# A mixture-of-experts block: gated values transposed by VectorE in 32x32 blocks, up products with one token group on all four strips

**Profile.** The page is one execution under the profiler, slowest core; times in us unless marked ns, Lnnn a source line. Parts: engine busy times, 40 slices in busy tenths (PEclk is TensorE's granted clock), DMA queues, the critical chain, the costliest instruction groups (busy, mean ns, idle before and its releaser), DMA issues.

```text
span 2043.5 us, 40941 instructions
## 1 busy us (share of the span) xinstructions
PE 1960.7 (96%) x18171; PEld 1213.8 (59%) x18171; DVE 737.0 (36%) x1419; ACT 576.5 (28%) x1062; POOL 27.5 (1%) x42
## 2 busy tenths in 40 slices
PE   6999999999899989999999999999999999999995
PEld 4786577875788647888886353534444453535343
DVE  4853665856664467666573000000000000000002
ACT  3232653445442364655353000100100000001001
POOL 1000000000000000000000000000000000000000
PEclk7989998999999998999998999999999999999997
DMA  9212521327542594456786999999999999999991
GB/s 337 73 47 102 206 84 55 119 102 284 188 168 83 191 344 166 165 186 191 200 302 264 343 406 400 394 409 385 417 379 415 384 410 393 403 402 392 409 362 71
DMA packets 179813, 543.05 MB, mean 266 GB/s; under 512 B 6778, under 2 KB 42257, under 8 KB 163132
## 3 DMA queue, kind: packets, MB, share of 16 engines
q1 hardware_dynamic: 175776, 528.63, 68.3%
q0 software_dynamic: 3104, 9.59, 1.3%
q10 hardware_dynamic: 764, 2.24, 0.3%
HBM read 535.19 MB, written 5.25 MB: 264 GB/s over the span
## 4 chain that ended last, share of the span: by engine, by line
PE 89%; DVE 5%; DMA 2%; ACT 2%; issue 1%; SPq 1%; POOL 0%; ACTq 0%; DVEq 0%; POOLq 0%; PEldq 0%
PE bank L757 83%; PE bank L795 2%; PE bank L1407 1%; DMA ring<-in_w_mod 1%; PE bank L866 1%; DVE ring_r L2112 1%; DMA ring<-in_ada_w 1%; DVE nmax L2149 1%; SPq L686 1%; PE bank L1070 1%; DVE H L2032 0%; DVE H_r L2041 0%; PE bank L827 0%; ACT ring_r L1583 0%; DVE scratch L1999 0%
## 5 line engine op out<-in xcount | busy, mean ns | idle before, releaser
L757 PE MATMUL bank<-scratch,modrow 128*32 128x384 f32 (+1 forms) x3840 | 358.3, 531 | 2.0 <-issue 2.0
L757 PE MATMUL bank<-H_r,ring_r 128*128 128x256 f32 (+2 forms) x1296 | 301.0, 314 | 1.4 <-ACT H_r L1494 1.4
L757 PE MATMUL bank<-scratch_r,ring_r 128*128 128x256 f32 (+2 forms) x1280 | 276.8, 343 | 6.3 <-ACT ring_r L1583 2.3
L757 PEld LDWEIGHTS bank<-scratch,modrow 128*32 128x32 f32 x3840 | 125.3, 110 | 224.5 <-issue 223.3
L757 PEld LDWEIGHTS bank<-scratch_r,ring_r 128*128 128x128 f32 (+1 forms) x1280 | 215.5, 194 | 37.0 <-issue 4.4
L757 PEld LDWEIGHTS bank<-H_r,ring_r 128*128 128x128 f32 (+1 forms) x1296 | 223.1, 189 | 18.5 <-ACT H_r L1494 1.3
L757 PE MATMUL bank<-ring,modrow 128*32 128x512 f32 (+1 forms) x2304 | 232.8, 557 | 0.0
L757 PE MATMUL bank<-ring,scratch 128*32 128x256 f32 (+1 forms) x4048 | 228.0, 380 | 0.0
L2573 DVE TENSOR_TENSOR H<-H,bank 128x512 f32<-128x512 f32 (+1 forms) x48 | 29.8, 621 | 483.6 <-PE bank L757 483.6
L757 PE MATMUL bank<-H_r,scratch_r 128*128 128x512 f32 x544 | 192.6, 399 | 0.9 <-DVE H_r L2052 0.5
L757 PE MATMUL bank<-scratch 128*32 128x256 f32 (+5 forms) x2160 | 190.7, 371 | 2.8 <-ACT scratch L1489 1.8
(11 more groups left out here) (249 smaller groups left out, 1715.7 us busy)
## 6 DMA issues: line engine op xcount, KB each, us to landing
ring<-in_moe_w SPq DMA_DIRECT2D x56, 2048.0 KB, 11.2
scratch<-in_moe_w SPq DMA_DIRECT2D x56, 1536.0 KB, 9.4
scratch<-in_moe_w SPq DMA_DIRECT2D x40, 2048.0 KB, 11.4
ring<-in_moe_w SPq DMA_DIRECT2D x40, 1536.0 KB, 10.3
ring<-in_ada_w SPq DMA_DIRECT2D x24, 2048.0 KB, 9.3
ring<-in_ff_w SPq DMA_DIRECT2D x14, 2048.0 KB, 7.8
ring<-in_w_mod SPq DMA_DIRECT2D x12, 2048.0 KB, 11.7
ring<-in_ff_w SPq DMA_DIRECT2D x8, 1792.0 KB, 8.4
```

The source lines that it names most:

```text
L757: m = nc.tensor.matmul(out_, w, x_, start=first, stop=last)
```

**Starting point.**

| what | before |
|---|---|
| median of 3 runs | 2037.84 us (2034.88 to 2044.91) |
| the profiled execution | 2045.29 us |
| its span on the core | 2043.5 us |
| TensorE busy in the span | 1960.7 us (96%) |
| VectorE, ScalarE busy | 737.0 us (36%), 576.5 us (28%) |
| chain of work that ended last, TensorE's share | 89% |
| bytes moved | 543.05 MB, mean 266 GB/s |

**Computes.**

```python
def swiglu(h, w1, w3, w2):
    return (jax.nn.silu(h @ w1) * (h @ w3)) @ w2

def moe_swiglu(h, router, w1, w3, w2):
    ...
    def expert_block(args):
        xe, e = args
        return swiglu(xe, w1[e], w3[e], w2[e])

    yb = lax.map(expert_block, (xb, block_e))
    y = jnp.zeros((T + 1, D), h.dtype).at[row_tok].add(yb.reshape(n_rows, D) * row_w[:, None])
    return y[:T]
```

**Patch.** In the up products every strip now holds the same token group. Strip `s` takes, of each tile of 128 weight columns, the 32 columns from `32 * s` on, so each strip still has a quarter of the chunk's columns. A bank then holds in partition `32 * s + token` the value of column `128 * c + 32 * s + i` at `32 * c + i`, and VectorE's transpose of 32x32 blocks turns the gated values into the layout that the down products want. TensorE's transposes and ScalarE's copies of them are gone, and with them the two semaphores between those engines; one semaphore counts VectorE's transposes.

```diff
-        HIDDEN_T = [view(M0 + 2048 + 1536 * i, GROUPS, (4, 3)[i], P) for i in range(2)]
+        HIDDEN_T = [view(M0 + 2048 + 1536 * i, GROUPS, (4, 3)[i] * P) for i in range(2)]
...
-                def up(b0, kind, st, taken, ready, before=lambda r: None, after=lambda q: None):
+                def up(b0, kind, st, taken, ready, before=lambda r: None):
...
-                                m = tiles(bank[b0 + r][:, 0:n], lambda g: HE[:, k, 32 * g:32 * g + 32],
-                                          HE[:, k, 32 * r:32 * r + 32], w[:, kl, :], n * r, n * GROUPS, k == 0, k == KT - 1)
+                                strips = w[:, kl, :].rearrange("p (c s i) -> p s c i", s=4, i=32)
+                                for strip in range(4):
+                                    m = product(bank[b0 + r][32 * strip:32 * strip + 32, 0:n],
+                                                HE[:, k, 32 * r:32 * r + 32], strips[:, strip, :, :], k == 0, k == KT - 1)
...
-                def turn_hidden(st):
-
-                    for r in range(GROUPS):
-                        pe.wait_ge(mult_done, j * 6 + (3 * st + r + 4))
-                        for i in range((4, 3)[st]):
-                            last = nc.tensor.transpose(bank[3 + r][:, P * i:P * i + P], HIDDEN[:, r, P * i:P * i + P], ident)
-                        last.then_inc(turned_ready, 1)
...
                     if q == 0:
-                        pe.wait_ge(turned_taken, j * 6 + (3 * st + 6))
+                        pe.wait_ge(turned, j * 6 + (3 * st + 6))
...
                         def part(g):
-                            return turned[:, q, i, 32 * g:32 * g + 32] if q < GROUPS else turned[:, g, i, SLOTS:P]
+                            return hidden[:, g, 32 * (rows * q + i):32 * (rows * q + i) + 32]
...
-                up(0, "w1", 1, silu_done, silu_bank, after=lambda q: turn_hidden(0) if q == 1 else None)
+                up(0, "w1", 1, silu_done, silu_bank)
...
-                up(3, "w3", 1, turned_taken, mult_bank)
+                up(3, "w3", 1, mult_done, mult_bank)
                 down(0, 2)
-                turn_hidden(1)
                 down(0, 3)
...
-                def turned(st):
-
-                    for r in range(GROUPS):
-                        act.wait_ge(turned_ready, j * 6 + (3 * st + r + 4))
-                        nc.scalar.activation(HIDDEN_T[st][:, r, :, :],
-                                             bank[3 + r][:, 0:WIDE[st]].rearrange("p (i s) -> p i s", s=P),
-                                             ACT.Copy).then_inc(turned_taken, 1)
...
-                        dve.wait_ge(turned_ready, j * 6 + (3 * st + r + 1))
+                        dve.wait_ge(turned, j * 6 + (3 * st + r + 1))
                         v.tensor_tensor(HIDDEN[:, r, 0:WIDE[st]], SIL[:, r, 0:WIDE[st]], bank[3 + r][:, 0:WIDE[st]],
                                         ALU.mult).then_inc(mult_done, 1)
+                        dve.wait_ge(mult_done, j * 6 + (3 * st + r + 4))
+                        v.transpose(HIDDEN_T[st][:, r, :], HIDDEN[:, r, 0:WIDE[st]]).then_inc(turned, 1)
```

More of the change, by code:

```diff
@@ L393, in build @@
         mult_done = sem("mult_done")
-        turned_ready = sem("turned_ready")
-        turned_taken = sem("turned_taken")
+        turned = sem("turned")
         tokens_ready = sem("tokens_ready")
@@ L1356, in _ @@
             pe.wait_ge(wide_taken, 4)
-            for primed in (silu_done, turned_ready, turned_taken, down_taken):
+            for primed in (silu_done, turned, down_taken):
                 pe.sem_inc(primed, 3)
@@ L1399, in up @@
                             release.append(weights_used[s])
-                        after(q)
-                def turn_hidden(st):
-                    for r in range(GROUPS):
-                        pe.wait_ge(mult_done, j * 6 + (3 * st + r + 4))
-                        for i in range((4, 3)[st]):
-                            last = nc.tensor.transpose(bank[3 + r][:, P * i:P * i + P], HIDDEN[:, r, P * i:P * i + P], ident)
-                        last.then_inc(turned_ready, 1)
                 def turn_tokens():
@@ L1424, in down @@
                     rows = (4, 3)[st]
-                    turned = HIDDEN_T[st]
+                    hidden = HIDDEN_T[st]
                     if q == 0:
-                        pe.wait_ge(turned_taken, j * 6 + (3 * st + 6))
+                        pe.wait_ge(turned, j * 6 + (3 * st + 6))
                     for i in range(rows):
@@ L1442, in expert_pass @@
                 pe.wait_ge(pick_ready, j + 3)
-                pe.wait_ge(turned_taken, j * 6 + 3)
+                pe.wait_ge(mult_done, j * 6 + 3)
                 pe.wait_ge(select_taken, j + 1)
                 select(5)
-                up(3, "w3", 0, turned_taken, mult_bank,
+                up(3, "w3", 0, mult_done, mult_bank,
                    lambda r: pe.wait_ge(select_taken, j + 2) if r == GROUPS - 1 else None)
-                up(0, "w1", 1, silu_done, silu_bank, after=lambda q: turn_hidden(0) if q == 1 else None)
+                up(0, "w1", 1, silu_done, silu_bank)
                 pe.wait_ge(down_taken, j * 3 + 3)
@@ L1898, in silu @@
                             .then_inc(silu_done, 1)
-                def turned(st):
-                    for r in range(GROUPS):
-                        act.wait_ge(turned_ready, j * 6 + (3 * st + r + 4))
-                        nc.scalar.activation(HIDDEN_T[st][:, r, :, :],
-                                             bank[3 + r][:, 0:WIDE[st]].rearrange("p (i s) -> p i s", s=P),
-                                             ACT.Copy).then_inc(turned_taken, 1)
                 silu(0)
-                turned(0)
                 silu(1)
-                turned(1)
                 tokens(0, j * 2 + 3)
```

**Forecast.** TensorE was taken to bound the expert stage; removing its transposes saves 8 x 2.59 = 20.7 us, so 2037.8 - 20.7 = 2017.1 us. Predicted 2017 us, 8 times in 10 between 2009 and 2031 us.

**After the run.** New time over old: 0.9888, so faster.

The changed kernel takes 2015.81 us (median of 4 runs, 2014.81 to 2022.33) against 2038.7 us of the kernel before (median of 4 runs, 2034.88 to 2044.91): a ratio of 0.9888, with a 95% interval of 0.9873 to 0.9903. That is 22.9 us less, or 19.8 to 25.9 us by the interval.

What follows compares the result with a forecast made beforehand.

Steps and rivals of the forecast that it cites:

- TensorE bounds the expert stage, and its transposes lie wholly on the path: Expert stage: TensorE busy all 300.00 us from 1680 to 1980 us; its 21 transposes of a pass all on the path.
- The size: 2.59 us a pass, 20.7 us in all: Transposes' two places in a pass: removing them saves 1.46 + 1.13 = 2.59 us, 20.7 us over eight experts.
- ScalarE's copies were off the path: ScalarE's copies of the transposes: they go too, but its wait for them was off the path.
- The up products cost the same: Up products, 591.1 us: same count, columns and four strips, so nothing was booked for them.
- 5% on them was the way to 2047 us: Up products' moving operand in runs of 32 columns: 5% slower adds 29.6 us; strongest way to a slower kernel.
- VectorE's transposes hide behind two blocks of down products: VectorE, three transposes in each stage: at 1.5 us each, done some 3 us after the last product, hidden behind 5.3 us blocks.
- The loads can run 2% faster, with chunks in hand: Weight loads: must run about 2% faster than 398 GB/s; with eight slots, most of the gain was expected to stay.

**Why the prediction was right.**

It forecast 2017 us, within 2009 to 2031, and the kernel took 2015.81 us, against 2038.7 us before.

- *TensorE bounds the expert stage, and its transposes lie wholly on the path.* Right, and shown: with TensorE's 21 transposes of a pass put back, their results unread, the changed kernel took 2039.47 us, 0.9999 of the time before (0.9989 to 1.0008), and a pass of the trace went back from 109.94 to 112.80 us. **This is the main cause of the gain: 2.87 us of TensorE's time in each of eight passes, 23.0 us, against 22.9 us measured (19.8 to 25.9).**
- *The size: 2.59 us a pass, 20.7 us in all, read as the time from the first transpose to the next product at both places of a pass where they stood.* This term was 10% too small: a pass became 2.87 us shorter. The first transpose also started some 0.12 us later behind the products ahead than the next products do now, and TensorE shows as busy in that time, so the span read did not hold it. With one transpose alone put back at each place it cost 0.40 and 0.39 us, and from there to twelve and nine each further one cost 0.11 us. So each place has a price of its own of about 0.29 us, whatever the number of transposes: 2 x 8 x 0.29 = 4.6 us of the 23.0. That this is the price of the change from four strips to the whole array and back is the likely reading, since the 0.12 us also stand ahead of the transposes of the next tokens; no run separates the other 0.17 us from whatever else a first transpose costs. The Trainium skill says the same in kind: its page "TensorEngine Tiling (Array Packing)", under "Key Properties", states that a change of tiling mode drains the engine. It gives no time; the traces agree so far as that such a place has a fixed price.
- *ScalarE's copies were off the path.* Right: they are absent from the kernel with the transposes put back, which is as slow as the kernel before.
- *The up products cost the same with one token group on all strips and moving operands in runs of 32 columns; 5% on them was the way to 2047 us.* The forecast had no row for this and allowed for it only in its range; that they cost the same was a guess, and it came out: 589.5 us of busy time against 591.1, and with the runs made contiguous the kernel took 2016.34 us, with the same 109.94 us a pass.
- *VectorE's transposes hide behind two blocks of down products.* Right. One of 128x384 takes 0.58 us, where 1.5 us had been allowed, and doubling them all left the kernel at 2016.61 us. In the changed kernel VectorE's busy time rose by 30.8 us, from 737.0 to 767.8, more than the 21.9 us that TensorE's transposes had shown as busy in the eight passes of the kernel before. So VectorE does not turn the tiles in less time; it has the time. The Trainium skill, "VectorE: DVE Perf Modes", "Rules for kernel authors", sends a 128x128 transpose to TensorE where PSUM may take the result, and one of 32x32 blocks to VectorE. Here the new strips, with 32 of each 128 weight columns on each, made blocks of 32x32 suffice, and the trace agrees that VectorE's blocks serve then (0.58 us for three tiles); no run here shows them against TensorE on the same tile.
- *The loads can run 2% faster, with chunks in hand.* Right so far as was needed: over the last six of the seven passes they went from 399 to 409 GB/s, a 2 MB chunk lands 13.1 us after its issue in place of 11.2 (those into the ring), and the load queue still waits 712.1 / 177 = 4.0 us for each buffer, against 4.1. How much faster TensorE could become before the loads bound it was not tried.

**What to carry to other kernels.**

Where one engine is busy throughout and another idles, count the first engine's instructions on the path and ask which can move, even if they take longer there, as long as they stay hidden: 31 us on VectorE bought 23 us on TensorE. Price what leaves TensorE from the start of the products ahead to the start of those behind, not from its first instruction, since a place where strips give way to the whole array had a price of its own here; a transpose that must stay is cheaper beside others at one place (0.11 us against 0.40). An arrangement of the operands that makes a cheaper transpose suffice may be free: test it alone, on the length of one pass in the trace, which agreed between kernels to 0.01 us where whole executions scattered by 5 us and more.

**What the runs showed of the hardware that was not expected.**

- A single 128x128 float32 transpose between four-strip products cost 0.39 to 0.40 us of TensorE, three and a half times a further one (0.11 us), at a full granted clock (1.00).
- A moving operand of float32 in runs of 32 columns, each 128 columns behind the last, streamed at the speed of one run of 384 or 512: 109.94 us a pass either way.
- VectorE's 32x32 transpose of 128x384 float32 took 0.58 us, about the 0.55 us of a multiplication of the same shape that reads a bank.
